# Retention states updated in place, and eight conditioning pieces moved from attention to a gate stage

### What is the reference?

```python
def trunk(x, c, pos, past, p):
    silu_c = jax.nn.silu(c)
    for l in range(DEPTH):                                    # 2
        mod = (silu_c @ p['w_ada'][l] + p['b_ada'][l]).reshape(B, N_MOD, D)      # 9 x 1024 per layer
        ...                                                    # SwiGLU, mixer, SwiGLU, each with three of the nine
# even mixer, retention (4 heads, dk = dv = 128; chunks of 128 tokens, the samples one of 8)
def step(s, inp):
    qb, kb, vb = inp
    att = jnp.einsum('bihd,bjhd->bhij', qb, kb) * decay[None]
    inner = jnp.einsum('bhij,bjhv->bihv', att, vb)
    cross = jnp.einsum('bihd,bhdv->bihv', qb, s) * q_dec[None, :, :, None]
    s = s * c_dec[None, :, None, None] + jnp.einsum('bjhd,bjhv->bhdv', kb * k_dec[None, :, :, None], vb)
    return s, inner + cross                                    # the last s is an output, too
```

### What does the change do?

Each of the four heads gets a state buffer: heads 0 and 1 keep their halves of the cached keys' buffer, heads 2 and 3 have `st_2` and `st_3`. VectorE writes the new states over the old, `s2` has a slot per head, and VectorE's wait for the stores is gone. GpSimd loads the states of heads 2 and 3 without waiting for an update. Head 2 loses its eight conditioning pieces, so attention has 24; gate1 has 6 + 6 + 2 pieces at its tiles 3, 11 and 17 where it had 6 at tile 9, and its finished units are turned at tiles 0, 7 and 19, not at 0 and 13.

```diff
-ADA_PLAN += [("attention", h, LENT) for h in range(RH - 1)]
+ADA_PLAN += [("attention", h, LENT) for h in range(RH - 2)]
 ADA_PLAN += [("attention", RH - 1, LENT // 2), ("attention", RH, LENT // 2)]
 ADA_PLAN += into("gate1", 2)
-ADA_PLAN += [("gate1", 9, 6)]
+ADA_PLAN += [("gate1", 3, 6), ("gate1", 11, 6), ("gate1", 17, 2)]
...
-             ("attention", 0): [5, 6, 7, 8, 9], ("gate1", 0): [10], ("gate1", 13): [11], ("gate2", 0): [12],
+             ("attention", 0): [5, 6, 7, 8], ("gate1", 0): [9], ("gate1", 7): [10], ("gate1", 19): [11], ("gate2", 0): [12],
...
-        st_in = rb("st_in", [P, NB, P])
-        st_out = rb("st_out", [P, NB, P])
+        st_2 = rb("st_2", [P, NB, P])
+        st_3 = rb("st_3", [P, NB, P])
...
-        s2 = rb("s2", [P, P])
+        s2 = rb("s2", [P, RH, P])
...
-            past = cached[:, :, 0, P * (h % 2):P * (h % 2 + 1)]
-            return st_in[:, :, :] if h == 2 else past
+            if h >= 2:
+                return (st_2, st_3)[h - 2][:, :, :]
+            return cached[:, :, 0, P * h:P * (h + 1)]
...
                 if h < RH - 2:
-                    gp.wait_ge(st_ready, h + 1)
                     gp.wait_ge(o_done, h + 1)
                     load_state(h + 2)
                 store_states(gp, h)
...
-            gp.dma_start(t["ret_p"][h], s2[:, :]).then_inc(st_stored, 16)
+            gp.dma_start(t["ret_p"][h], s2[:, h, :]).then_inc(st_stored, 16)
             gp.wait_ge(st_ready, h + 1)
-            gp.dma_start(t["ret_s"][:, h].rearrange("b d v -> d b v"), st_out[:, :, :]).then_inc(st_stored, 16)
+            gp.dma_start(t["ret_s"][:, h].rearrange("b d v -> d b v"), state_of(h)).then_inc(st_stored, 16)
...
-                    pe.wait_ge(row_ready, 7 + h)
+                    if h < RH - 2:
+                        pe.wait_ge(row_ready, 7 + h)
                     logits(2 * h + 2)
...
-                if h < RH - 1:
+                if h < RH - 2:
                     ada_copy(6 + h)
-                else:
+                elif h == RH - 1:
...
-            ada_copy(9)
+            ada_copy(8)
...
-                    last = dve.scalar_tensor_tensor(st_out[:, 4 * i:4 * i + 4, :], state_of(h)[:, 4 * i:4 * i + 4, :],
+                    last = dve.scalar_tensor_tensor(state_of(h)[:, 4 * i:4 * i + 4, :], state_of(h)[:, 4 * i:4 * i + 4, :],
...
-                if h:
-                    dve.wait_ge(st_stored, 32 * h)
-                dve.scalar_tensor_tensor(s2[:, :], s1[:, :], CDEC_P[h], ps[:, 2, P:2 * P], ALU.mult, ALU.add)\
+                dve.scalar_tensor_tensor(s2[:, h, :], s1[:, :], CDEC_P[h], ps[:, 2, P:2 * P], ALU.mult, ALU.add)\
...
-                    src = ps[:, 4, 0:ADA_COLS] if 6 <= u < 10 else ps[:, B_ADA[u % 2], 0:ADA_COLS]
+                    src = ps[:, 4, 0:ADA_COLS] if 6 <= u < 9 else ps[:, B_ADA[u % 2], 0:ADA_COLS]
...
-            ada_load(gp, ADA_PIECES["gate1", 9])
+            for i in (3, 11, 17):
+                ada_load(gp, ADA_PIECES["gate1", i])
```

### Where does the old version spend its time?

One profiled execution on the slowest core, in us unless ns is written; L12 is line 12 of the kernel. 1 busy time (PEld: TensorE's weight loads), 2 busy tenths in 40 slices (PEclk: granted clock), 3 DMA queues, 4 the chain that ended last, 5 costly groups with the idle time before them and its releaser, 6 DMA issues.

```text
span 1344.9 us, 24363 instructions
## 1 busy us (share of the span) xinstructions
PE 1315.0 (98%) x9746; PEld 1241.2 (92%) x9746; DVE 786.8 (59%) x1446; ACT 624.6 (46%) x1075; POOL 115.1 (9%) x207
## 2 busy tenths in 40 slices
PE   6999999999999999999999999999999999999998
PEld 4999999989975889999998999999988989999997
DVE  5544444578888885445456644445578895444443
ACT  5433334454543654343444543434468764443333
POOL 1100000023011130000000200000030120000000
PEclk9999999999999999999999999999999999999999
DMA  9865646547469736644544546454556734444442
GB/s 379 304 209 192 216 159 245 160 154 252 154 257 362 279 131 234 227 150 147 192 149 155 204 161 221 151 179 153 171 220 202 284 118 137 145 155 146 129 145 87
DMA packets 78642, 259.48 MB, mean 193 GB/s; under 512 B 10225, under 2 KB 20193, under 8 KB 77393
## 3 DMA queue, kind: packets, MB, share of 16 engines
q1 hardware_dynamic: 61664, 198.04, 43.4%
q0 software_dynamic: 16736, 59.44, 12.1%
q10 hardware_dynamic: 144, 0.66, 0.1%
HBM read 253.87 MB, written 4.23 MB: 192 GB/s over the span
## 4 chain that ended last, share of the span: by engine, by line
PE 86%; DVE 7%; DMA 2%; issue 2%; ACT 1%; POOL 1%; DVEq 0%; ACTq 0%; POOLq 0%
PE ps L1731 28%; PE ps L1733 27%; PE ps L1732 27%; PE ps L1799 2%; DMA out_ret_s<-st_out 2%; DVE w_lo L2307 1%; DVE f L2392 1%; DVE f L2375 1%; PE ps L1356 1%; DVE x L2379 0%; DMA ones_d<-in_ones_d 0%; DVE f L2397 0%; PE ps L1895 0%; DVE xn_lo L2387 0%; PE ps L1815 0%
## 5 line engine op out<-in xcount | busy, mean ns | idle before, releaser
L1731 PE MATMUL ps<-xn_hi,w_hi 128*128 128x320 f32 x1800 | 564.4, 314 | 9.7 <-DVE xn_lo L2387 7.6
L1733 PE MATMUL ps<-xn_hi,w_lo 128*128 128x320 f32 x1800 | 556.2, 309 | 0.0
L1732 PE MATMUL ps<-xn_lo,w_hi 128*128 128x320 f32 x1800 | 556.1, 309 | 0.0
L2307 DVE TENSOR_TENSOR w_lo<-w_raw,w_hi 128x1024 fp32r<-128x1024 f32 (+1 forms) x357 | 381.9, 1107 | 112.2 <-ACT w_hi L2079 111.8
L2079 ACT ACTIVATE w_hi<-w_raw 128x1024 fp32r<-128x1024 f32 x362 | 330.7, 959 | 76.4 <-PE ps L1733 72.7
L1731 PEld LDWEIGHTS ps<-xn_hi,w_hi 128*128 128x128 f32 x1800 | 337.9, 188 | 25.4 <-issue 11.4
L1732 PEld LDWEIGHTS ps<-xn_lo,w_hi 128*128 128x128 f32 x1800 | 338.0, 188 | 0.4
L1733 PEld LDWEIGHTS ps<-xn_hi,w_lo 128*128 128x128 f32 x1800 | 337.9, 188 | 0.0
L1731 PE MATMUL ps<-mid_hi,w_hi 128*128 128x320 f32 x704 | 218.2, 310 | 0.5 <-DVE w_lo L2307 0.5
L1732 PE MATMUL ps<-mid_lo,w_hi 128*128 128x320 f32 x704 | 217.5, 309 | 0.0
L1733 PE MATMUL ps<-mid_hi,w_lo 128*128 128x320 f32 x704 | 217.4, 309 | 0.0
(11 more groups left out here) (338 smaller groups left out, 1031.2 us busy)
## 6 DMA issues: line engine op xcount, KB each, us to landing
w_raw<-in_gu SPq DMA_DIRECT2D x176, 512.0 KB, 4.7
a_raw<-in_ada POOLq DMA_DIRECT2D x76, 512.0 KB, 7.1
w_raw<-in_down SPq DMA_DIRECT2D x64, 512.0 KB, 3.6
w_raw<-in_pj SPq DMA_DIRECT2D x57, 512.0 KB, 4.8
w_raw<-in_down SPq DMA_DIRECT2D x64, 192.0 KB, 3.6
ex_xn<-in_ada POOLq DMA_DIRECT2D x16, 512.0 KB, 5.9
w_raw<-in_ada SPq DMA_DIRECT2D x16, 512.0 KB, 6.4
front<-in_front SPq DMA_DIRECT2D x5, 1024.0 KB, 13.8
```

What stands on the lines that cost most here:

```text
L1731: pe.matmul(out, hi, xhi, start=start, stop=False)
L1732: pe.matmul(out, hi, xlo, start=False, stop=False)
L1733: return pe.matmul(out, w_lo[s][:, w_at:w_at + P], xhi, start=False, stop=stop)
L2307: dve.tensor_tensor(w_lo[s][:, cols], w_raw[:, s, cols], w_hi[s][:, cols].bitcast(F32), ALU.subtract).then_inc(w_split, 1)
```

### How long did it take before?

| what | value |
|---|---|
| median of three runs | 1346.69 us |
| profiled execution, its own time | 1346.59 us |
| span of the profiled execution | 1344.9 us |
| PE (TensorE matmuls) busy | 1315.0 us, 98% |
| DVE (VectorE) busy | 786.8 us, 59% |
| ACT (ScalarE) busy | 624.6 us, 46% |
| 393.8 to 436.2 us (head 0's state update to its place in the last head), 42.4 us: PE busy | 12.89 + 13.96 + 12.12 us |
| the same: DVE busy | 10.17 + 11.96 + 11.99 us |
| 484 to 590 us (into gate1), 106 us: PE busy | 104.47 us |
| chain that ended last: PE | 86% |

### What did the forecast say?

TensorE or VectorE can be last in attention; TensorE alone sets gate1. Gate1's 3.7 us plus 0.1 for interruptions, less 2.65 in attention, gives some 1.1 us more: 1347.8 us, range 1345.2 to 1349.7.

### Faster or slower?

The kernel needs nearly the same time, 0.17% more.

| | before | changed |
|---|---|---|
| median, 20 runs each | 1346.86 us | 1349.27 us |
| lowest to highest | 1346.10 to 1349.97 | 1348.08 to 1352.65 |
| ratio, 95% interval | | 1.0017 (1.0011 to 1.0023) |
| profiled execution, its own time | 1346.59 us | 1352.65 us |
| its span | 1344.9 us | 1350.8 us |

The kernel is slower by 2.4 us, 0.17%. The profiled execution of the changed kernel reached the first logits product of attention 3.6 us late (at 387.24 us, before at 383.65), because TensorE was slow for longer in the first stage: sixteen conditioning products took 1.94 us there, and 1.07 us before. The highest times of either kernel suggest that more of their executions start in this way. What follows is therefore counted within stretches, not from the span's start.

A forecast was written before the change was run, and what follows sets the result against it.

The forecast's parts named there:

- VectorE, not TensorE, sets head 2: Attention, head 2: with pieces and store wait gone, VectorE's gapless operations remain; head 2 ends 2.6 us earlier, 2.65 taken off.
- the two things removed: Attention, head 2: VectorE's 2.61 us store wait and TensorE's pieces, 1.93 then some 1.9 us, overlap and do not add up.
- Head 1's store wait: Attention, head 1: the 1.07 us wait is worth next to nothing, as TensorE is still busy with eight pieces that stay.
- Gate1 pays in full: Gate1, a stage without slack: eight more pieces at 0.47 us each cost 3.7 us of TensorE.
- two more interruptions: Gate1: two more places where the pieces interrupt the tiles may cost 0.1 us.
- the moved turn: Turning one unit in gate1 and not in even_out is about even.
- the last head move up by all that head 2 gained: Attention, last head: it had no store wait, so it moves up by the same 2.6 us as head 2's end.
- The named danger: Attention, head 2: VectorE meets another wait, attention returns under 1 us, gate1 pays in full: 1350.3 us; slower 0.14.

### Why was the prediction near and still a microsecond short?

**Main cause.** The kernel became 2.4 us slower because the change moves eight conditioning pieces (products of TensorE, 0.47 us each) from a stage in which TensorE had spare time into one in which it has none. Gate1 became 4.33 us longer (144.37 to 148.70 us from its first turn to the next stage), while attention gave back 2.69 us at head 2 and then lost 1.06 us of that again to a fall of TensorE's clock. With 0.45 us won in the even output stage and 0.23 us lost ahead of head 2 this is +2.48 us; the medians say +2.41 (1346.86 to 1349.27).

**VectorE, not TensorE, sets head 2 once the pieces and the store wait are gone.** The forecast took 2.65 us off there, the length of the store wait, because VectorE's operations run without a gap up to it; 2.69 us was measured (7.11 to 4.42 us from head 2's state products to its last transposes). This step held. So did the view that the two things removed, VectorE's wait for the state stores and TensorE's eight pieces, lie side by side and do not add up: with the wait alone removed the same stretch became 0.78 us shorter, with the pieces alone moved it stayed (7.10 us), and with both it became 2.69 us shorter.

**Head 1's store wait was worth nothing.** The forecast gave it no price, as TensorE's pieces stay there. This held too: VectorE's wait of 1.07 us for the stores turned into one of 1.09 us for TensorE's logits.

**Gate1 pays in full.** The forecast had eight times 0.47 us, 3.7, and 0.1 us for two more interruptions, with the moved turn about even. The pieces cost 0.47 us each in the changed kernel as well, with no idle time ahead. With eight of them left out but for one short product each, gate1 gave back 1.41 us although TensorE then waited 1.37 us for a transfer. Turning one unit less won 0.45 us in the even output stage, and one more turn took 0.38 us in gate1; 4.33 - 3.7 - 0.38 leaves some 0.25 us, which by elimination goes to the interruptions. Together 3.88 us were lost in gate1 and the even output stage, where the forecast had 3.8.

**The missing term is TensorE's clock.** The forecast let TensorE stand idle at head 2 as if that were free, and had the last head move up by all that head 2 gained. The pieces had kept it busy; without them it waits 1.75 us for VectorE, and behind that the granted clock is at 0.50 (1.2 of 2.4 GHz) for 3.4 us, with six transposes at 1.54 us in the place of 0.87; VectorE waits 0.80 us for them, so the slow stretch lies on the path. Three products that nothing reads, put into the gap, did not move the next operation, but kept the clock at 1.00, and the stretch from there to the end of attention went back from 25.49 to 24.44 us (24.43 before). The forecast was 1.1 us more than before, and 2.4 were measured; the clock is 1.05 us of this 1.3 us. The Trainium skill's page "TensorE: Matmul & The Clock Gate", section "What's actually happening", says that this clock has two levels and follows how busy TensorE has been; the trace agrees, with 0.50 behind the gap and 1.00 with the gap filled. The rest of the 1.3 us is near the 0.23 us ahead of head 2, for which no cause was shown: this stretch varies from 34.70 to 34.93 us among the profiles compared.

**The named danger was not the one that came.** The forecast's strongest way to slower was that head 2 would only meet another wait, a transfer or ScalarE, and that attention would return under 1 us, with 1350.3 us for the whole. The measured 1349.27 us lies between that and the forecast of 1347.8, so the time alone does not tell the two apart; the stretches do. Head 2 returned all that was forecast; what took a part back was the speed of the operations behind the gap.

**What the change was worth by halves.** With a state buffer per head and no wait for the stores, and all pieces left where they were, the kernel took 1345.49 us against 1346.93 (ratio 0.9992, 0.9983 to 1.0000), 1.4 us less. With the pieces alone moved it took 1352.49 us, 5.6 us more. The two together cost 2.4 us, less than the sum of 4.1: head 2 gives 0.78 us and nothing by halves but 2.69 us together, since VectorE can use the room that the pieces leave only when it does not wait for the stores.

### What carries over to other kernels?

Filler work is cheap where TensorE waits for others and has its full price where TensorE is the limit; before moving it, take from the trace what the place that loses it gives back, which is the wait of the next engine in line, not the work's own length. And a gap in TensorE is not free even where another engine sets the time: look at the granted clock behind it, and leave useful work in the gap. Here 1.56 us of products in it were enough; less was not tried. Where two removed costs lie side by side, remove each alone as well; here one of the halves was a small gain and the other the whole loss.

### What did the runs show of the hardware?

A gap of 1.75 us ahead of head 2's last transposes was followed by a fall of TensorE's clock to 0.50 for 3.4 us in all three profiles that have this gap: two of the changed kernel and one of the same kernel with shortened products in gate1. In both profiles with three products in the gap there was no fall at this place.

Runs without a profile agree. Of the changed kernel's first 20 runs one had a mean clock of 1.000; it took 1348.08 us, the least of all. Of its next 11 again one had, with 1347.89 us, the least of them. A fall of 3.4 us to half speed takes 0.0013 off the mean over 1346 us, so by this estimate these two runs had none, and they lie near the 1347.8 us that was forecast without it. So the fall comes in most executions, not in every one. The other 19 of the 20 had 0.997 to 0.999. Six of them, at 0.997, took 1349.88 to 1350.82 us, about 1.2 us over the ten that took 1348.71 to 1349.46 us at 0.998 or 0.999; no run of the six was profiled, so whether their clock fell twice is not shown.

The kernel before had gaps of up to 0.92 us in attention and no fall there. In one profile of the kernel with the gap filled, waits of 0.91 and 0.65 us close to each other at head 0 were followed by a fall. How much idle time it takes was not measured. In the kernel with the pieces alone moved the gap is 4.43 us long, and the fall comes within it: that kernel was at half speed for 6.8 us, yet lost no more than 1.03 us, since TensorE had nothing to do for much of that time.
